# Block ends by output columns, and gate products spread through the routing

## The edit

The last pair of units of a block forms one half of the output columns (512) after the other, instead of both together, and signals each half. The residual is added half by half; the squares are summed half by half (`left_root`, `right_root`), and the inverse root is made in fewer small steps (`root_inverse`). At q = 1 and 2 the transposes of tile 0 are issued inside `deep_pair`, before its last six products, and `first_pair` no longer waits for the whole residual. On ScalarE the rounding of unit n + 1 is moved behind the transposed activations, and at q = 3 into the routing. In `route` the gate products are alternated with the logits' products; nine gate products and two products with zeros stand ahead of the places' products, two gate products and six with zeros behind them (before: none ahead by choice, five with zeros behind).

```diff
+            def deep_pair(q, j, x_hi, x_lo, kt0, banks):
+
+                wait_split(pe, j + 1, 0)
+                for t, pair in enumerate(banks):
+                    tok = slice(t * P, t * P + P)
+                    for half, bank in enumerate(pair):
+                        for u in range(2):
+                            s = (j + u) % SPLIT
+                            if t == 1 and half == 1 and u == 1 and q < 3:
+                                turn_normed(q, 0)
+                            for k in range(2):
+                                cols = slice(k * 1024 + half * 512, k * 1024 + half * 512 + 512)
+                                two(ps[:, bank, :], x_hi[:, kt0 + 2 * u + k, tok], x_lo[:, kt0 + 2 * u + k, tok],
+                                    w_hi[:, s, cols], start=False)
+                                last = third(ps[:, bank, :], x_hi[:, kt0 + 2 * u + k, tok], w_lo[:, s, cols],
+                                             stop=(u == 1 and k == 1))
+                            if t == 1 and half == 1:
+                                last.then_inc(unit_used, 1)
+                        if half == 0:
+                            last.then_inc(left_summed, 1)
+                    if t == 0:
+                        last.then_inc(tile0_summed, 1)
 
             def first_pair(q, j, banks):
 
...
                 if q == 0:
                     keep_warm(14)
-                turn_normed(q, 0)
-                if q:
-                    pe.wait_ge(res_added, 2 * q)
+                    turn_normed(q, 0)
+                if q == 2:
+                    pe.wait_ge(res_left, 4)
                 for u in range(2):
                     pe.wait_ge(xT_hi_ready, 4 * q + u + 1)
                     rounded_products(u, 0, 0)
...
+                def gate_rounded(t, k):
+                    if k % 2 == 0:
+                        wait_hi(pe, MOE0, 0, k // 2)
+                    mm(ps[:, t, :], xT_hi[:, k, t * P:t * P + P], w_hi[:, s, k * 512:k * 512 + 512],
+                       start=(k == 0), stop=False, skip_group_check=True)
+
+                def gate_rest(t, k):
+                    mm(ps[:, t, :], xT_lo[:, k, t * P:t * P + P], w_hi[:, s, k * 512:k * 512 + 512],
+                       start=False, stop=False, skip_group_check=True)
+
+                def gate_remainder(t, k):
+                    if k % 2 == 0:
+                        wait_split(pe, MOE0, 0, k // 2)
+                    return third(ps[:, t, :], xT_hi[:, k, t * P:t * P + P], w_lo[:, s, k * 512:k * 512 + 512],
+                                 stop=(k == 3))
+
+                def logit_rounded(t, ks):
                     for k in ks:
-                        if k % 2 == 0:
-                            wait_split(pe, MOE0, 0, k // 2)
-                        last = third(ps[:, t, :], xT_hi[:, k, t * P:t * P + P], w_lo[:, s, k * 512:k * 512 + 512],
-                                     stop=(k == 3))
-                    return last
-
-                def logits_hi(t, half):
-                    pe.wait_ge(xT_hi_ready, 13 + 2 * t + half)
-                    for k in range(4 * half, 4 * half + 4):
                         mm(ps[:, 6, 2 * t * NEXP:2 * (t + 1) * NEXP], xT_hi[:, k, t * P:t * P + P],
                            rt[:, k, :], start=(k == 0), stop=False, skip_group_check=True)
 
...
                 keep_warm(2)
                 pe.wait_ge(res_added, 6)
                 pe.wait_ge(xT_hi_ready, 13)
-                early_rounded(0)
-                for half in range(2):
-                    logits_hi(0, half)
-                logits_lo(0, 0)
+                for k in range(4):
+                    gate_rounded(0, k)
+                pe.wait_ge(xT_lo_ready, 13)
+                for k in range(4):
+                    gate_rest(0, k)
+                    logit_rounded(0, (k,))
+                pe.wait_ge(xT_hi_ready, 14)
+                for k in range(2):
+                    logit_rounded(0, (4 + 2 * k, 5 + 2 * k))
+                    gate_remainder(0, k)
+                logit_rest(0, range(4))
                 turn_normed(3, 1)
-                logits_lo(0, 1)
-                early_remainder(0, (0,))
-                logits_hi(1, 0)
-                early_remainder(0, (1,))
-                logits_hi(1, 1)
-                logits_lo(1, 0)
-                logits_lo(1, 1).then_inc(logits_ps, 1)
-                early_remainder(0, (2, 3)).then_inc(early_ps, 1)
-                early_rounded(1)
-                early_remainder(1, (0, 1, 2, 3)).then_inc(unit_used, 1)
+                pe.wait_ge(xT_lo_ready, 14)
+                logit_rest(0, (4, 5))
+                gate_remainder(0, 2)
+                logit_rest(0, (6, 7))
+                pe.wait_ge(xT_hi_ready, 15)
+                logit_rounded(1, range(4))
+                gate_remainder(0, 3).then_inc(early_ps, 1)
+                pe.wait_ge(xT_hi_ready, 16)
+                logit_rounded(1, range(4, 8))
+                pe.wait_ge(xT_lo_ready, 15)
+                logit_rest(1, range(4))
+                gate_rounded(1, 0)
+                pe.wait_ge(xT_lo_ready, 16)
+                logit_rest(1, range(4, 8)).then_inc(logits_ps, 1)
+                for k in range(1, 4):
+                    gate_rounded(1, k)
+                for k in range(4):
+                    gate_rest(1, k)
+                for k in range(2):
+                    gate_remainder(1, k)
+                for _ in range(2):
+                    mm(ps[:, 3, :], zeros[:, 0:P], zeros[:], start=True, stop=True)
 
                 pe.wait_ge(consts_in, 16)
                 pe.wait_ge(chosen_ready, 1)
...
                 mm(ps[:, 2, 0:8], const("ones"), chosen[:, 0, :], start=True, stop=False)
                 mm(ps[:, 2, 0:8], const("ones"), chosen[:, 1, :], start=False, stop=True).then_inc(totals_ps, 1)
-                for _ in range(5):
+                for k in (2, 3):
+                    last = gate_remainder(1, k)
+                last.then_inc(unit_used, 1)
+                for _ in range(6):
...
+            def left_root(q, t):
+
+                act.wait_ge(res_left, 2 * q + t - 1)
+                chain(run(wide[:, t, 0:512], res[:, t, 0:512], ACT.Square, accum_out=stat[:, t:t + 1]))
+                chain(run(stat[:, 12 + t:13 + t], stat[:, t:t + 1], ACT.Identity, scale=1.0 / D, bias=EPS))
+
+            def right_root(q, t):
+
+                act.wait_ge(res_added, 2 * q + t - 1)
+                run(wide[:, t, 512:D], res[:, t, 512:D], ACT.Square, accum_out=stat[:, 10 + t:11 + t])\
+                    .then_inc(squares_ready, 1)
+                act.wait_ge(squares_ready, 2 * q + t - 1)
+                run(stat[:, 2 + t:3 + t], stat[:, 10 + t:11 + t], ACT.Sqrt, scale=1.0 / D,
+                    bias=stat[:, 12 + t:13 + t]).then_inc(root_ready, 1)
+
...
                 ready_root(q)
-                act.wait_ge(res_added, 2 * q - 1)
-                root(0)
-                split_hi(act, n + 1)
+                left_root(q, 0)
+                right_root(q, 0)
+                left_root(q, 1)
                 turn_normed(q, 0, (0,))
                 if q < 3:
                     turn_normed(q, 0, (1,))
-                act.wait_ge(res_added, 2 * q)
-                root(1)
-                if q < 3:
+                    split_hi(act, n + 1, halves=(0,))
+                    right_root(q, 1)
+                    split_hi(act, n + 1, halves=(1,))
                     turn_normed(q, 1)
                     split_hi(act, n + 2)
                 else:
+                    right_root(q, 1)
                     turn_normed(q, 0, (1,))
...
-            split_hi(act, MOE0 + 2)
+            split_hi(act, MOE0 + 1)
             act.wait_ge(gap_ready, 1)
             run(prob[:, 2:4], prob[:, 0:2], ACT.Exp).then_inc(gap_exp, 1)
+            split_hi(act, MOE0 + 2)
...
+            def root_inverse(t, ready):
+
+                o, tmp = stat[:, 4 + t:5 + t], stat[:, 6 + t:7 + t]
+                chain(v.tensor_scalar(tmp, stat[:, t:t + 1], -0.5 / D, -0.5 * EPS, ALU.mult, ALU.add))
+                dve.wait_ge(root_ready, ready)
+                chain(v.reciprocal(o, stat[:, 2 + t:3 + t]))
+                chain(v.scalar_tensor_tensor(tmp, tmp, o, o, ALU.mult, ALU.mult))
+                chain(v.scalar_tensor_tensor(o, tmp, 1.5, o, ALU.add, ALU.mult))
+
             def normalise_tile(q, t):
-                dve.wait_ge(root_ready, 2 * q + t + 1)
-                rsqrt(stat[:, 4 + t:5 + t], stat[:, 2 + t:3 + t], stat[:, t:t + 1], 1.0 / D, stat[:, 6 + t:7 + t])
+                if q:
+                    dve.wait_ge(squares_ready, 2 * q + t - 1)
+                    chain(v.tensor_tensor(stat[:, t:t + 1], stat[:, t:t + 1], stat[:, 10 + t:11 + t], ALU.add))
+                else:
+                    dve.wait_ge(root_ready, t + 1)
+                root_inverse(t, 2 * q + t + 1)
                 dve.wait_ge(norm_w_in, 16 * (q + 1))
...
-                def add_residual(t):
```

(55 more changed lines are left out.)

## The computation

```python
for layer in range(2):                       # x: (1, 256, 1024) float32
    h = rmsnorm(x, mix_norm_w[layer])
    x = x + hybrid_mixer(h, ...)             # ends with merged @ w_out (1024 x 1024)
    h = rmsnorm(x, ffn_norm_w[layer])
    if layer == 0:
        x = x + (silu(h @ w_gate) * (h @ w_up)) @ w_down      # D_FF = 3584
    else:
        logits = h @ w_router                # 8 experts
        top_v, top_i = lax.top_k(logits, 2)
        combine = sum(one_hot(top_i, 8) * softmax(top_v)[..., None])
        for e in range(8):
            out += combine[..., e:e+1] * swiglu(h, w_gate[e], w_up[e], w_down[e])
        x = x + out
return rmsnorm(x, final_norm_w)
```

## Baseline

| | before |
|---|---|
| median of 3 runs | 1749.18 us (1749.12 to 1752.47) |
| the profiled execution, its time | 1753.84 us |
| the profiled execution, its span | 1752.1 us |
| TensorE busy | 1735.4 us (99%) |
| VectorE busy | 1355.8 us (77%) |
| ScalarE busy | 1112.2 us (63%) |
| TensorE's share of the chain that ended last | 98% |
| HBM read | 484.96 MB |
| TensorE waiting on another engine, by the table of waits | 5.9 us in 8 waits |

### One profiled run, no edit

The page is one execution under the profiler, slowest core; times in us unless marked ns, Lnnn a source line. Parts: engine busy times, 40 slices in busy tenths (PEclk is TensorE's granted clock), DMA queues, the critical chain, the costliest instruction groups (busy, mean ns, idle before and its releaser), DMA issues.

```text
span 1752.1 us, 24161 instructions
## 1 busy us (share of the span) xinstructions
PE 1735.4 (99%) x8301; PEld 1444.3 (82%) x8312; DVE 1355.8 (77%) x1406; ACT 1112.2 (63%) x1280; POOL 4.6 (0%) x11
## 2 busy tenths in 40 slices
PE   8999999999999999999999999999999999999997
PEld 6898888888888988888888888888888888888886
DVE  7765565444577755679899889999899999989987
ACT  4655454444356444467777777777777777777776
POOL 0000000000000000000000000000000000000000
PEclk9999999999999999989999999999999999999999
DMA  9544555555555455849999989999899999899990
GB/s 355 173 156 157 192 168 205 192 192 172 194 176 177 156 170 181 304 165 382 370 361 362 377 310 389 367 357 365 316 380 373 361 360 381 323 366 374 370 364 26
DMA packets 208536, 486.88 MB, mean 278 GB/s; under 512 B 8620, under 2 KB 9940, under 8 KB 208468
## 3 DMA queue, kind: packets, MB, share of 16 engines
q1 hardware_dynamic: 206852, 483.41, 77.3%
q10 hardware_dynamic: 1616, 2.62, 0.4%
HBM read 484.96 MB, written 1.05 MB: 277 GB/s over the span
## 4 chain that ended last, share of the span: by engine, by line
PE 98%; DVE 1%; DMA 0%; ACT 0%; issue 0%; SPq 0%
PE ps L590 29%; PE ps L585 28%; PE ps L586 28%; PE ps L656 3%; PE ps L639 1%; PE ps L648 1%; PE ps L641 1%; PE ps L708 1%; PE ps L704 1%; DMA raw<-in_w_in_dram 0%; PE ps L1041 0%; PE ps L1042 0%; PE ps L1146 0%; PE ps L1147 0%; PE ps L844 0%; PE ps L781 0%
## 5 line engine op out<-in xcount | busy, mean ns | idle before, releaser
L431 DVE TENSOR_TENSOR w_lo<-raw,w_hi 128x1024 fp32r<-128x1024 f32 x580 | 678.4, 1220 | 182.0 <-ACT w_hi L424 180.0
L424 ACT ACTIVATE w_hi<-raw 128x1024 fp32r<-128x1024 f32 x578 | 576.6, 1055 | 253.5 <-PE ps L590 247.0
L431 DVE TENSOR_TENSOR w_lo<-deep,w_hi 128x1024 fp32r<-128x1024 f32 x336 | 392.1, 1220 | 42.5 <-ACT w_hi L424 42.1
L424 ACT ACTIVATE w_hi<-deep 128x1024 fp32r<-128x1024 f32 x336 | 334.5, 1055 | 76.5 <-PE ps L590 76.4
L585 PE MATMUL ps<-w_hi,ex_hi 128*128 128x512 f32 x900 | 357.1, 397 | 0.0
L586 PE MATMUL ps<-w_hi,ex_lo 128*128 128x512 f32 x892 | 347.6, 390 | 0.0
L590 PE MATMUL ps<-w_lo,ex_hi 128*128 128x512 f32 x900 | 278.2, 390 | 0.0
L585 PE MATMUL ps<-w_hi,xT_hi 128*128 128x512 f32 x624 | 245.2, 393 | 0.0
L586 PE MATMUL ps<-w_hi,xT_lo 128*128 128x512 f32 x624 | 243.0, 389 | 0.0
L590 PEld LDWEIGHTS ps<-w_lo,ex_hi 128*128 128x128 f32 x900 | 168.9, 188 | 36.1
L585 PEld LDWEIGHTS ps<-w_hi,ex_hi 128*128 128x128 f32 x900 | 169.1, 188 | 34.6 <-issue 0.2
(11 more groups left out here) (271 smaller groups left out, 1505.4 us busy)
## 6 DMA issues: line engine op xcount, KB each, us to landing
deep<-in_moe_w_gate_dram SPq DMA_DIRECT2D x64, 1024.0 KB, 7.2
raw<-in_moe_w_down_dram SPq DMA_DIRECT2D x64, 1024.0 KB, 6.6
raw<-in_w_in_dram SPq DMA_DIRECT2D x60, 1024.0 KB, 5.4
deep<-in_moe_w_up_dram SPq DMA_DIRECT2D x56, 1024.0 KB, 7.3
raw<-in_moe_w_up_dram SPq DMA_DIRECT2D x56, 1024.0 KB, 7.6
raw<-in_moe_w_gate_dram SPq DMA_DIRECT2D x48, 1024.0 KB, 7.3
deep<-in_moe_w_down_dram SPq DMA_DIRECT2D x48, 1024.0 KB, 6.2
raw<-in_dense_w_gate_dram SPq DMA_DIRECT2D x14, 1024.0 KB, 5.1
```

The lines of the kernel that those rows point to most:

```text
L424: nc.scalar.activation(w_hi[:, j % SPLIT, part], unit[:, part], ACT.Copy).then_inc(hi_ready, 1)
L431: nc.vector.tensor_tensor(w_lo[:, j % SPLIT, part], source(j)[0][:, part], w_hi[:, j % SPLIT, part].bitcast(F32), ALU.subtract).then_inc(l ...
```

## Forecast, written ahead of the run

TensorE was taken to bound the kernel almost everywhere. From 1749.2 us, 1.2 came off for block ends, 0.2 was added for later splits, 5.7 came off for the routing: 1742.5 us, range 1740.0 to 1747.5.

## On the chip

New time over old: 0.9987, so close to no change.

Over 20 executions each, the kernel after takes 1748.24 us (1748.10 to 1749.74) and the kernel before 1750.89 us (1749.11 to 1753.96). The ratio is 0.9987, 95% interval 0.9981 to 0.9993. So the change saves about 2.3 us (1750.89 x 0.0013); forecast were 6.7 us, with 1742.5 us as the time.

What follows compares the result with a forecast made beforehand.

Steps and rivals of the forecast that it cites:

- 5.7 us for the routing: Routing: full-clock logits and places' products right at the choice start the gather about 6 us earlier; 5.7 us in the sum.
- The pieces named for the routing: Routing: logits' sums some 3 us earlier, places 2.4 instead of 5.9 us after the logits, zeros holding half a microsecond.
- The block ends give 1.0 us: Block ends at q = 1 and 2: transposes hidden behind the last six products, 0.6 us each; later splits return 0.2.
- this earlier tile: Routing: tile 1 is normalised about 1 us earlier after the change.
- The clock falls after a stretch with idle TensorE: Routing from 749 us: granted clock falls to 0.50; four products start per microsecond, against ten in two at 1.00.
- The logits 3 us earlier, the places right behind the choice and not 3.5 us behind it: Routing: logits' sums some 3 us earlier at full clock; places' products, ready at 757.52 but started at 761.03, no longer queue.
- Six zeros may hold the gather by half a microsecond: Routing: six zero products behind the places may delay the gather by half a microsecond, already counted.
- The other side: Routing: clock falls anyway, gate products and zeros cost over 3 us more, gather gains 1 us; 1750 us. Slower: chance 0.04.

## Review

### Why the prediction was wrong

**The step that failed: one execution's loss was subtracted from another execution's time.** The prediction took 5.7 us off in the routing because the trace showed it at half clock, and took them off 1749.18 us. That time belongs to executions which had no half-clock stretch there. The main cause of the measured outcome is this: at full clock the kernel before already needs 14.52 us from the out projection's last product to the gather, and the kernel after needs 14.56 us. A second trace of the unchanged kernel, with a span of 1747.4 us, shows it; the first had a span of 1752.1 us, and the 4.7 us between them are all in the routing. The reordered routing can give back only what the half clock takes, in the executions in which it takes something. Of the 2.65 us by which the medians differ, 1.0 us is the lower time of the shortest executions; the rest is that long executions became rare (17 of 20 lie under 1748.5 us after, 7 of 20 under 1750 us before).

Without its 5.7 us for the routing the prediction's own sum gives 1749.2 - 1.0 = 1748.2 us, and 1748.24 was measured. That closeness is luck: the block ends gave 1.8 us and the new order of the routing took 0.7 back, as the next points show.

The warning was in the material: the profiled execution took 1753.84 us beside a median of 1749.18 of three runs. Had the saving been set against the execution in which it was read, the forecast would have been 1753.84 - 6.7 = 1747.1 us for the profiled execution after; it took 1748.23. The remaining 1.1 us is a second, smaller miss: in the routing alone the two traces differ by 4.7 us, not by 5.7. (The pieces named for the routing, 3 and 3.5 less 0.5 us, add up to 6.0; the sum took 5.7.)

**"The block ends give 1.0 us": right there, and short by an effect in the routing.** With the half-column block ends, and ScalarE's and VectorE's order that goes with them, but TensorE's old order in the routing, the routing is reached 1.14 us earlier. But tile 1 is also normalised sooner in the routing, which shortens that by a further 0.67 us, 1.81 us in all by the traces at full clock. The prediction had this earlier tile ("about 1 us") and booked it under the routing. The shortest executions agree: 1749.11 us before, 1747.05 with the block ends alone. The block ends alone carry the gain of the shortest executions; with TensorE's new order in the routing and nothing else the shortest took 1749.41 us.

**"The clock falls after a stretch with idle TensorE": the direction holds, the certainty did not.** The idle stretch at 749 us is the same in both traces of before (busy 0.55 and 0.58 of that microsecond), and only in one does the granted clock fall to 0.50 (1.2 GHz) and stay there for some 10 us. The price of half clock was read from unlike products, four in a microsecond against ten in two; the same four gate products take 1.70 us at half clock and 0.92 at full. Filling the gap ahead of the second tile's transposes with three zero products, and nothing else, brought 9 of 10 executions to the lowest level, against 26 of 70 unfilled. The Trainium skill says, in "TensorE: Matmul & The Clock Gate", Part 1 on the HAM clock gate, which sets the granted clock, that at the start of a kernel its effect is "run-variable" and the same kernel meets different numbers of slow matmuls in different runs. The two traces of one unchanged program show such a difference in mid-kernel: one without a half-clock stretch in the routing, one with about 10 us of it. Why the clock falls in one execution and not in another stays open. Only this one gap was filled as a test, and it cannot be the whole cause: in the trace with the block ends alone the idle time there is gone, and five of those ten executions were still 1.7 to 3.3 us longer than the shortest.

**"The logits 3 us earlier, the places right behind the choice and not 3.5 us behind it": the size came from the clock.** In the half-clock trace the reduction of the logits starts 11.1 us behind the out projection (755.09 - 743.96); at full clock it is 9.20 us before the change and 9.21 after it. With the block ends alone it is 8.53 us (751.39 - 742.86): the gate products alternated with the logits cost 0.68 us. The queue ahead of the places was sized in the same way. Before the change fourteen gate products stand between the logits' products and the places' products. At half clock the places start 3.68 us behind the start of the last step of the choice (761.03 - 757.35), in the full-clock execution of the same program 0.87 us behind it (756.33 - 755.46), and after the change 0.33 us. So moving the queue saves 0.54 us at full clock, not 3.5.

**"Six zeros may hold the gather by half a microsecond": right, and it ate that gain.** `put_in` is complete at 756.95 us and the gather starts at 757.51. With three zeros instead of six it starts 14.06 us behind the out projection instead of 14.56, and the kernel takes 1747.68 us; with all eight zeros left out it is 14.07 us and 1747.70 us. So the new order costs 0.68, gives 0.54 and costs 0.58 again (places to gather 2.77 us instead of 2.19, 0.5 of it by the last three zeros), 0.7 us in all against the block ends alone, which is what the spans show (1746.4 and 1745.6 us, less the 0.1 us by which the routing is reached later).

**What the new order does buy** is fewer long executions: 17 of 20 on the lowest level, against 5 of 10 with the block ends alone; and, with the old block ends, 9 of 10 against 26 of 70. The two effects cancel in the median: 1748.24 us for the whole change, 1748.07 for the block ends alone; their ratios to before, 0.9987 (0.9981 to 0.9993) and 0.9985 (0.9975 to 0.9994), do not separate them.

**The other side** was put at 1750 us, with the clock falling all the same. It did not in most executions, and the direction held: the interval of the ratio, 0.9981 to 0.9993, lies below 1. But the measured time lies 0.7 us above the upper end of the range, 1747.5 us, since the range too took a saving in the routing off 1749.2 us, the time of executions that had nothing to save there.

### What to carry to other kernels

A loss that is read in a trace may be taken only off the time of that same execution. Where the profiled execution is longer than the median by more than the runs' scatter, first ask whether the stretch in question looks the same in a short execution; a second trace of the unchanged kernel answers it. Where the clock falls in a thin stretch, first fill the idle time with a few products in place: here, on the old block ends, three of them brought as many executions near the shortest as a reordering did (9 of 10 each), and the reordering cost 0.3 us at full clock there and 0.7 us on the new block ends. Products with zeros are free only up to the point at which the next input is ready.

### What the runs showed of the hardware

One unchanged program on one core took times on four levels some 1.6 us apart: 1749.1, 1750.8, 1752.4 and 1754.1 us. In the traces the lengthening goes with a stretch at half clock: some 10 us in the execution of 1753.84 us, some 3 us in one of 1751.06 us (of a kernel whose others took 1749.0 to 1749.6), and none in the routing of the two traced executions with spans of 1747.4 and 1746.4 us (before and after the change). No execution of the unchanged kernel on the levels of 1750.8 and 1752.4 us was traced; that theirs are stretches of the same kind, but shorter, is an inference. The same four products took 0.92 us at full clock and 1.70 us at half. In the trace whose clock fell for 10 us, the longest idle time between TensorE's products in the 6 us ahead of the fall was 0.45 us:
```profile
749.47 1.06 PE L656 MATMUL ps<-cst,wide 128*128 128x128 f32 x8 [0.45 <-DVE wide L1621]
```
The mean granted clock of a whole execution says little of it: 0.993 to 0.995 on the upper two levels, but 0.995 to 0.997 on both lower ones.
